# Layer ends of a hybrid decoder trunk: squares by halves, transposes by halves of the width, last copies on two engines

### Which function is being tuned?

```python
def rms_norm(x, g):
    xf = x.astype(jnp.float32)
    y = xf * lax.rsqrt(jnp.mean(xf * xf, axis=-1, keepdims=True) + EPS)
    return (y * g.astype(jnp.float32)).astype(x.dtype)
...
    for layer in range(DEPTH):
        i = layer // 2
        h = rms_norm(x, norm_mix_g[layer])
        if layer % 2 == 0:
            mix = even_mixer(h, ab_w_in[i], ...)     # h @ w_in, two attentions, @ w_out
        else:
            mix = odd_mixer(h, c_w_in[i], ...)       # h @ w_in with 16 forget-gate columns, attention, @ w_out
        x = x + mix
        h = rms_norm(x, norm_ffn_g[layer])
        x = x + hier_moe(h, ...)                     # top 2 of 16 experts: silu(h@gate) * (h@up) @ down
    return x
```

### What does the change do?

The squares of layer 0 stay as they are. Those at the start of layer 1 become four of half width: two read the accumulators of the second block of tokens, the other two the copied x_sb of the first. The two halves are added in VectorE's first step of the root. The normed tokens go to the second half of qk_flat (rooted) and no longer to hn, over which the high part lies. The four groups are transposed and scaled in the order first half of the width of both blocks, then second half, and what reads hT waits for one half at a time: the high part, the forget product and the first unit's product. VectorE's copies of the last two accumulators in layer 0 wait for the squares that read them. Behind the last layer ScalarE copies the last two accumulators, VectorE the first two.

```diff
--- before.py
+++ after.py
@@ -79,6 +79,7 @@
 STEPS = 2 * UNITS
 SCALE = HD ** -0.5
 ROOTS_EVEN = 5
+BY_HALF = (0, 2, 1, 3)
 
 
 
@@ -109,7 +110,7 @@
         self.scores_psum = shared["scores_psum"]
         self.exp_done = shared["exp_done"]
 
-        self.squared = sem("squared")
+        self.squared = shared["squared"]
         self.sumsq_psum = sem("sumsq_psum")
         self.root_done = sem("root_done")
         self.root_spread = sem("root_spread")
@@ -273,6 +274,7 @@
         last_quads = sb("last_quads", [P, LAYERS], I32)
 
         qk_flat = qkT[:, :, :].rearrange("p a b -> p (a b)")
+        rooted = qk_flat[:, NT * D:].rearrange("p (t d) -> p t d", t=NT)
         xT = work[0][:, :].rearrange("p (s h t) -> p s h t", s=SUB, h=2)
         sig = work[1][:, :]
         hid = sig
@@ -306,6 +308,7 @@
         lam_sums = sem("lam_sums")
         lam_exp = sem("lam_exp")
         out_stored = sem("out_stored")
+        rest_out = sem("rest_out")
         wout_loaded = sem("wout_loaded")
 
         logits_psum = sem("logits_psum")
@@ -320,7 +323,7 @@
         tokens_low_made = sem("tokens_low_made")
         rank_psum = sem("rank_psum")
         shared = {name: sem(name) for name in (
-            "rsq_in", "rsq_guess", "hn_ready", "w_high", "w_low",
+            "squared", "rsq_in", "rsq_guess", "hn_ready", "w_high", "w_low",
             "out_psum", "x_mixed", "ht_psum", "ht_ready",
             "proj_psum", "proj_out", "o_psum", "o_ready", "scores_psum", "exp_done")}
         layers = []
@@ -373,6 +376,19 @@
 
             names = ("mix", "qk") + (("sub",) if layer == 0 else ()) + ("ffn0", "ffn1")
             return names.index(which) + 1 + ROOTS_EVEN * layer
+
+        def squares_by(layer, which):
+
+            counts = (("mix", NT if layer == 0 else 2 * NT), ("ffn0", 2), ("ffn1", 2))
+            n = 3 * NT * layer
+            for name, count in counts:
+                n += count
+                if name == which:
+                    return n
+
+        def scattered_all(quad, q):
+
+            return quad * (4 * QUAD) + (4 * (QUAD - 1) + q + 1)
 
         def place(k, u):
 
@@ -519,7 +535,10 @@
                         sp.wait_ge(s.unit_used[u], last_quad * USES[u] + USES[u])
                         load_win(layer + 1, u)
             for q in range(4):
-                sp.wait_ge(layers[-1].moe_out, q + 1)
+                if q < 2:
+                    sp.wait_ge(layers[-1].moe_out, q + 1)
+                else:
+                    sp.wait_ge(rest_out, q - 1)
                 t, h = q // 2, q % 2
                 sp.dma_start(out[0, t * P:(t + 1) * P, HALF * h:HALF * (h + 1)],
                              x_sb[:, t, HALF * h:HALF * (h + 1)]).then_inc(out_stored, 16)
@@ -692,15 +711,12 @@
                 for t in range(NT):
                     if layer == 0:
                         act.wait_ge(x_loaded, 16 * NT)
-                    else:
-                        act.wait_ge(layers[layer - 1].moe_out, 2 * (t + 1))
-                    sum_squares(s, t)
-                root_guess(s, roots_before(layer, "mix"), P, 0, NT)
+                        sum_squares(s, t)
+                root_guess(s, roots_before(layer, "mix"), P, 0, NT, 1.0 if layer == 0 else 1.0 / D)
                 if not whole(layer, 0):
                     weights_high(layer, 0)
-                act.wait_ge(s.ht_psum, 8 * layer + 4)
-                act.wait_ge(s.ht_ready, 8 * layer + 4)
                 for h in range(2):
+                    act.wait_ge(s.ht_ready, 8 * layer + 2 * (h + 1))
                     part = slice(SUB * h, SUB * (h + 1))
                     act.activation(h_high[:, part, :], hT[:, part, :], ACT.Copy
                                    ).then_inc(tokens_high, 1)
@@ -769,7 +785,19 @@
                         leave_gathered(after)
                         act.wait_ge(*used(s, quad, k, 5))
                         act.activation(y, Y[:, :], ACT.Copy).then_inc(s.y_out, 1)
-
+                for q in (2, 3):
+                    act.wait_ge(s.scattered, scattered_all(last_quad, q))
+                    if layer + 1 == LAYERS:
+                        act.activation(x_sb[:, 1, HALF * (q - 2):HALF * (q - 1)], ACC[q][:, :],
+                                       ACT.Copy).then_inc(rest_out, 1)
+                        continue
+                    act.activation(qk_flat[:, HALF * q:HALF * (q + 1)], ACC[q][:, :], ACT.Square,
+                                   accum_out=ssq[:, q:q + 1]).then_inc(squares_summed, 1)
+                for q in range(2 if layer + 1 < LAYERS else 0):
+                    act.wait_ge(s.moe_out, q + 1)
+                    act.activation(qk_flat[:, HALF * q:HALF * (q + 1)],
+                                   x_sb[:, 0, HALF * q:HALF * (q + 1)], ACT.Square,
+                                   accum_out=ssq[:, q:q + 1]).then_inc(squares_summed, 1)
 
 
         @block.vector
@@ -806,7 +834,8 @@
                 s = layers[layer]
                 for g in groups:
                     t, h = g // 2, g % 2
-                    dve.wait_ge(s.ht_psum, 8 * layer + 4 * n + g + 1)
+                    place_of_g = g if n else BY_HALF.index(g)
+                    dve.wait_ge(s.ht_psum, 8 * layer + 4 * n + place_of_g + 1)
                     tt(hT[:, SUB * h:SUB * (h + 1), P * t:P * (t + 1)],
                        bank[first_bank + g][:, :].rearrange("p (c t) -> p c t", c=SUB),
                        gains(table, layer, h, P), ALU.mult).then_inc(s.ht_ready, 1)
@@ -814,15 +843,25 @@
             def mix_norm(layer):
 
                 s = layers[layer]
-                dve.wait_ge(squares_summed, 3 * NT * layer + NT)
-                own(root(s, roots_before(layer, "mix"), ssq[:, 0:NT], P, 0, NT, D))
+                dve.wait_ge(squares_summed, squares_by(layer, "mix"))
+                if layer == 0:
+                    own(root(s, roots_before(layer, "mix"), ssq[:, 0:NT], P, 0, NT, D))
+                else:
+                    xs, ys, tmp = root_x[:, 0:NT], root_y[:, 0:NT], root_t[:, 0:NT]
+                    halves = ssq[:, :].rearrange("p (t h) -> p h t", h=2)
+                    stt(xs, halves[:, 0, :], D * EPS, halves[:, 1, :], ALU.add, ALU.add
+                        ).then_inc(s.rsq_in, 1)
+                    dve.wait_ge(s.rsq_guess, roots_before(layer, "mix"))
+                    own(stt(tmp, xs, -0.5 / D, ys, ALU.mult, ALU.mult))
+                    own(tt(tmp, tmp, ys, ALU.mult))
+                    own(stt(ys, tmp, 1.5, ys, ALU.add, ALU.mult))
                 for t in range(NT):
-                    ts(hn[:, t, :], x_sb[:, t, :], root_y[:, t:t + 1], None, ALU.mult
+                    ts(rooted[:, t, :], x_sb[:, t, :], root_y[:, t:t + 1], None, ALU.mult
                        ).then_inc(s.hn_ready, 1)
                 dve.wait_ge(first_gains, FIRST_GAINS)
                 if layer > 0:
                     dve.wait_ge(gains_loaded, GAINS)
-                leave_transposed(layer, 0, gain_mix, range(4), 2)
+                leave_transposed(layer, 0, gain_mix, BY_HALF, 2)
 
             def mixed_and_normed(layer):
 
@@ -835,7 +874,7 @@
 
                 def norm(t):
                     xs, ys, tmp = root_x[:, t:t + 1], root_y[:, t:t + 1], root_t[:, t:t + 1]
-                    dve.wait_ge(squares_summed, 3 * NT * layer + NT + 2 * (t + 1))
+                    dve.wait_ge(squares_summed, squares_by(layer, f"ffn{t}"))
                     stt(xs, ssq[:, 2 * t:2 * t + 1], D * EPS, ssq[:, 2 * t + 1:2 * t + 2], ALU.add,
                         ALU.add).then_inc(s.rsq_in, 1)
                     dve.wait_ge(s.rsq_guess, roots_before(layer, f"ffn{t}"))
@@ -1193,9 +1232,10 @@
                         nc.vector.tensor_copy(giveT[k % 2][:, :], GATE[:, 0:T]
                                               ).then_inc(s.giveT_ready, 1)
                         make_give(layer, turns(quad, k + 1))
-                for q in range(4):
-
-                    dve.wait_ge(s.scattered, last_quad * (4 * QUAD) + (4 * (QUAD - 1) + q + 1))
+                for q in range(4 if layer + 1 < LAYERS else 2):
+                    dve.wait_ge(s.scattered, scattered_all(last_quad, q))
+                    if q >= 2:
+                        dve.wait_ge(squares_summed, squares_by(layer, "ffn1") + q - 1)
                     nc.vector.tensor_copy(x_sb[:, q // 2, HALF * (q % 2):HALF * (q % 2 + 1)],
                                           ACC[q][:, :]).then_inc(s.moe_out, 1)
 
@@ -1216,7 +1256,7 @@
                         pe.wait_ge(s.x_mixed, 4 * layer + g + 1)
                     for c in range(SUB):
                         last = nc.tensor.transpose(bank[first_bank + g][:, P * c:P * (c + 1)],
-                                                   by_chunk((hn, x_sb)[n], t, h, c), ident[:, :])
+                                                   by_chunk((rooted, x_sb)[n], t, h, c), ident[:, :])
                     last.then_inc(s.ht_psum, 1)
 
             def scores(layer, j):
@@ -1330,13 +1370,14 @@
```

(10 more changed lines are left out.)

### What did one profiled run look like?

One profiled execution on the slowest core, in us unless ns is written; L12 is line 12 of the kernel. 1 busy time (PEld: TensorE's weight loads), 2 busy tenths in 40 slices (PEclk: granted clock), 3 DMA queues, 4 the chain that ended last, 5 costly groups with the idle time before them and its releaser, 6 DMA issues.

```text
span 1194.1 us, 13832 instructions
## 1 busy us (share of the span) xinstructions
PE 1134.8 (95%) x5646; PEld 523.8 (44%) x5646; DVE 431.7 (36%) x768; ACT 173.1 (15%) x338; POOL 8.1 (1%) x36
## 2 busy tenths in 40 slices
PE   6997999999999999999889989999999999999997
PEld 5984443333333333333379854433333333333332
DVE  4645243232222332232276571533222323322223
ACT  3416200000000000000044161100000000000000
POOL 2000000000000000000000000000000000000000
PEclk9999999999999999999999999999999999999999
DMA  9678259999999999999995382799999999999996
GB/s 359 175 294 319 104 225 425 429 428 428 429 429 428 429 428 428 429 429 429 415 353 189 143 338 85 314 428 429 426 429 428 429 429 429 428 428 428 429 429 267
DMA packets 53903, 439.28 MB, mean 368 GB/s; under 512 B 14192, under 2 KB 14192, under 8 KB 29296
## 3 DMA queue, kind: packets, MB, share of 16 engines
q1 hardware_dynamic: 53872, 438.85, 88.8%
HBM read 437.79 MB, written 1.05 MB: 367 GB/s over the span
## 4 chain that ended last, share of the span: by engine, by line
PE 84%; DMA 8%; DVE 4%; ACT 2%; issue 1%; SPq 1%; another core or an unknown queue 0%; DVEq 0%; ACTq 0%
PE bank L1493 49%; PE bank L1390 8%; PE bank L1430 5%; PE bank L1472 4%; PE bank L1505 4%; DMA ring<-in_moe_w_gate 4%; DMA ring<-in_moe_w_up 4%; PE bank L1385 3%; PE bank L1537 1%; PE bank L1481 1%; PE bank L1307 1%; PE bank L1218 1%; PE bank L1530 1%; PE bank L1400 1%; PE bank L1258 1%
## 5 line engine op out<-in xcount | busy, mean ns | idle before, releaser
L1493 PE MATMUL bank<-ring,work 128*64 128x512 f32 x2304 | 510.8, 594 | 11.1 <-DVE work L1190 6.3
L1493 PEld LDWEIGHTS bank<-ring,work 128*64 128x64 f32 x2304 | 161.6, 137 | 343.2 <-issue 327.3
L1180 DVE TENSOR_SCALAR work<-work 128x512 f32<-128x512 f32 x32 | 13.6, 426 | 456.2 <-ACT work L768 456.2
L1182 DVE RECIPROCAL work<-work 128x512 f32<-128x512 f32 x32 | 107.3, 3353 | 1.1
L771 ACT ACTIVATE attention<-bank 128x512 f32<-128x512 f32 x32 | 19.1, 597 | 531.2 <-PE bank L1493 531.2
L1472 PE MATMUL bank<-x_sb,root_y 128*64 128x512 f32 x272 | 65.6, 604 | 2.2 <-DVE root_y L1074 2.2
L1187 DVE TENSOR_TENSOR work<-bank,work 128x512 f32<-128x512 f32 x32 | 22.1, 691 | 113.1 <-PE bank L1493 113.1
L1493 PE MATMUL bank<-ring_over_qk,work 128*64 128x512 f32 x256 | 57.7, 593 | 2.5 <-DMA ring_over_qk<-in_moe_w_gate 2.5
L1493 PE MATMUL bank<-ring_over_v,work 128*64 128x512 f32 x256 | 57.6, 592 | 0.0
L1493 PE MATMUL bank<-ring_spare,work 128*64 128x512 f32 x256 | 57.6, 592 | 0.0
L1430 PE MATMUL bank<-ring,hn 128*128 128x512 f32 x128 | 55.7, 594 | 1.2 <-ACT hn L684 0.7
(11 more groups left out here) (218 smaller groups left out, 936.6 us busy)
## 6 DMA issues: line engine op xcount, KB each, us to landing
ring<-in_moe_w_gate SPq DMA_DIRECT2D x48, 2048.0 KB, 27.0
ring<-in_moe_w_up SPq DMA_DIRECT2D x48, 2048.0 KB, 29.1
ring<-in_moe_w_down SPq DMA_DIRECT2D x48, 2048.0 KB, 27.6
ring_over_qk<-in_moe_w_gate SPq DMA_DIRECT2D x16, 2048.0 KB, 30.3
ring_over_v<-in_moe_w_up SPq DMA_DIRECT2D x16, 2048.0 KB, 30.1
ring_spare<-in_moe_w_down SPq DMA_DIRECT2D x16, 2048.0 KB, 30.8
ring<-in_ab_w_in SPq DMA_DIRECT2D x12, 1024.0 KB, 14.1
ring<-in_c_w_in SPq DMA_DIRECT2D x12, 1024.0 KB, 14.5
```

The lines of the kernel that those rows point to most:

```text
L1182: nc.vector.reciprocal(sig, sig).then_inc(s.gate_step, 1)
L1493: last = mm(b[SLOTS * half:SLOTS * (half + 1), :], left(h, k), expert_rhs(slot, k, half), start=(h == 0 and k == 0), stop=(h == 1 and k == ...
```

### What were the times without the change?

| what | value |
|---|---|
| median of 3 runs | 1200.9 us |
| lowest and highest run | 1196.27 and 1200.99 us |
| the profiled execution: its own time | 1195.83 us |
| the profiled execution: its span in the trace | 1194.1 us |
| TensorE busy | 1134.8 us (95%) |
| VectorE busy | 431.7 us (36%) |
| ScalarE busy | 173.1 us (15%) |
| bytes moved, mean rate | 439.28 MB, 368 GB/s |
| chain that ended last: PE, DMA, DVE, ACT | 84%, 8%, 4%, 2% |

### Did it help?

About level: a run takes 0.31% less time than it did.

| | before | after |
|---|---|---|
| median of 12 runs each | 1198.61 us | 1195.13 us |
| lowest and highest run | 1195.83 and 1201.15 us | 1193.35 and 1196.99 us |
| profiled execution, its span | 1195.83 us, 1194.1 us | 1195.60 us, 1193.9 us |

The ratio after to before is 0.9969, with a 95% interval of 0.9958 to 0.9979: about 3.7 us faster, at least 2.5 and at most 5.0. In a second series of twelve runs the changed kernel had a median of 1194.99 us and a ratio of 0.9972 (0.9958 to 0.9986). The forecast was 1.5 us. The two profiled executions differ by 0.2 us only, so two spans side by side do not show the gain; it has to be found stretch by stretch.

A forecast was written before the change was run, and what follows sets the result against it. The prediction took TensorE and the transfers as nearly always busy in the expert loops, outside the change. Savings of 0.8 + 0.35 + 0.3, about 1.5 us of 1200.9, gave 1199.4 us, with an 80% range of 1194.9 to 1201.8.

The forecast's parts named there:

- Start, forecast 0.8 us: Start of layer 0: scaling the width's first half first lets the first projection begin at once, about 0.8 us less.
- The overlap: Start of layer 0: the product on unrounded tokens works off its first four chunks while the last half is scaled.
- the price: Start of layer 0: TensorE idles 0.83 us between last transpose and first projection; about 0.8 us of it saved.
- the carrying through: After the start: the saving should last, as the transfer queue is half idle ahead of the expert loops and released by TensorE.
- waits for weights: Strongest way to the other side: late squares outweigh earlier transposes and later weight waits absorb the early start, ending at 1201.9 us.
- Boundary, forecast 0.35 us: Between the layers: squares cost 0.3 us more, the forget product can start about 0.65 us earlier; net about 0.35 us less.
- The squares: Between the layers, ScalarE: four half-width squares at about 0.75 us each with read end near 602.3, not 602.0; 0.3 us lost.
- The forget product: Behind the layer boundary's transposes: no longer waits for the last scaling, so can start about 0.65 us earlier.
- End, forecast 0.3 us: Kernel end: with ScalarE taking the last two copies, the last copy ends and last store leaves about 0.3 us earlier.
- the forecast of 1199.4 us: Whole kernel: 1199.4 us from 1200.9, no difference by the 0.5% bound; chance 0.88 within 0.5%, 0.09 faster, 0.03 slower.

### Why the gain was 3.7 us where 1.5 were forecast

Most of the gain is not a shorter chain but TensorE running at half its rate less often. The old start left TensorE idle for 0.83 us ahead of its first projection, and in about half of the executions it then ran at half its rate until about 19 us: the first 64 products took 16.20 us and not 14.05, and the kernel 2.2 us more. That is about 1.1 us of the mean, an estimate. With only that idle place filled the kernel took 0.12% less (0 to 0.24%), 1.4 us. A shorter chain is shown at the layer boundary alone, 0.95 us. A third part, up to 1.3 us, goes with runs of the old kernel at a lower mean clock; what ends them is open.

- **Start, forecast 0.8 us.** The forecast said that the first four chunks can be multiplied while the last half is scaled, that this saves the idle time, and that the saved start carries through. The overlap held: what follows the first 64 products began at 27.49 and not 28.34 us. Two steps failed. The first is the price, the idle time by its length alone: the one profile at hand had a full-rate start, and the forecast put the half-rate start at nothing. The second is the carrying through. When the expert loop of layer 0 began, two profiles of the changed kernel stood at 173.23 and 173.59 us and one with the start alone at 173.31, the old kernel at 172.63 and 172.85 after a full-rate start and at 175.40 after a half-rate one. So the 0.85 us was gone, and not by waits for weights, which the forecast named as its danger: between the first projection and the expert loop these kernels lost 0.6 to 1.4 us against the old one. In the first of these profiles TensorE ran for most of 8 us at half its clock in the router, in the second the attention took longer. With the idle place put back and all else changed, the six fastest runs took 1193.5 to 1194.7 us, and the six fastest of the changed kernel 1193.4 to 1194.8. What the new start is worth is that it avoids the half-rate start.
- **Does the idle time bring the half rate about?** Of six profiles that keep the idle place three had it, of five without it none did, though one of these lost 0.6 us. In one call 15 of 23 runs of the old kernel were in slower groups, 2.3 us above the rest at a mean clock of 0.994 and 2.6 at 0.991, and of 11 with the idle place filled none was. With the idle place put back into the changed kernel 4 of 12 runs lay above 1198 us, against 1 of 24 without it. This supports it well and leaves a doubt: the interval of the filled kernel ends at no change, with the idle place put back the median rose by 0.5 us only, and idle time was not told apart from the work that filled it. The start alone was 1.6 us faster (0.2 to 2.9).
- **Boundary, forecast 0.35 us, measured about 0.95.** From the first copy to the first projection's third block three profiles before took 17.58, 17.35 and 17.60 us, two after 16.53 and 16.61. Two terms were mis-sized. The squares were to lose 0.3 us and gained 0.32, because a half-width square was priced at 0.75 us with its read and followed the last after 0.57 to 0.61. The forget product was to start 0.65 us earlier and came 1.0 us sooner behind the transposes. In the trace of before the transposes end at 607.77, which is modelled, and the product waited 0.78 us beyond that; after, it began 0.2 us ahead of their modelled end. A wait of 0.31 us for the low part, not forecast, gave a third of that back. That the boundary alone is faster could not be shown by its time: its ratio was 0.9989 with an interval up to 1.0002. The shares of squares and order are from the traces only, as neither was run by itself.
- **End, forecast 0.3 us, measured nothing.** The last copy ended 0.5 us sooner behind the first and the last store was issued 0.17 us sooner, but from the first copy to the end took 5.21 and 5.25 us with the change and 5.18 to 5.25 without. What decides the landing of that store was not tried.
- **Runs at a lower clock.** The mean granted clock was 0.991 or less in 29 of 63 runs of the old kernel and in none of 24 of the changed one. Without the 29 the mean of the old kernel is 1197.51 us and not 1198.83, so that 2.3 of the 3.6 us between the means is left. The two groups overlap with the half-rate starts, so 1.3 us is an upper bound. With the start or the boundary changed alone 2 of 12 runs were at that clock, with the idle place filled 5 of 11. No such run was profiled; where it loses its time and which part of the change ends it is not shown.
- **The sum.** About 1.1 for the half-rate starts, 0.95 for the boundary and up to 1.3 for the lower clock are up to 3.4 of the measured 3.7 us (2.5 to 5.0), with nothing for the early start itself. The first and the last are estimates from counts of runs. The median forecast for before, 1200.9, came from three runs, and twelve gave 1198.6; the forecast of 1199.4 us was too high by that as well.

Adding large products to both routers did not close the gap: the two kernels still differed by 3.5 us. Half-clock stretches remained there, so this does not clear the router.

The Trainium skill, "TensorE: Matmul & The Clock Gate", Part 1, says that "the default state is throttled, and activity releases the throttle", and that the window in which it looks at activity is free-running and "doesn't reset when your kernel starts". The two start rates agree with the first: 6 products in 2 us at first, 11 later. That one program started at either rate, with the same idle time ahead (0.83 us in both), fits the second and does not prove it.

### What carries over to other kernels?

Where TensorE has just begun to work, an idle place can cost more than its length (here 0.83 us of it, and 2.2 us in about half of the executions); fill it, or let the work behind it start on the half of its input that is ready. Follow a saving to the next long stage before counting it: here 0.85 us saved at the start was gone at the expert loop. Look at the runs one by one, with their mean granted clock, as a median over two groups hides both. Before pricing a change, profile the kernel two or three times and cut the spans at fixed places: here equal programs differed by 2.2 us at the start and by 2.2 us in a router, and one pair of profiles showed 0.2 us of a gain of 3.7. Price small instructions by the distance between their starts, and take the start of a following product from the weight loads, not from a modelled end.

### What did the runs show of the hardware?

- At the start the granted clock reads 1.00 while the products run at about half rate (6 and not 11 in 2 us, from 16 to 18 us). At the layer boundary, in the attention and in the routers the same column does fall, to as low as 0.50 in a stretch of 4 us. The Trainium skill, "TensorE: Matmul & The Clock Gate", section "Seeing it yourself", warns that such clock events in a trace have been "observed to be unreliable"; here the count of products decides.
- Where the half-clock stretch falls differs between executions and between kernels: in layer 0 at the attention in the first profile of before (0.67 in 108 to 112 us), at the router in the first of after (0.58 and 0.56 in 160 to 168 us), and with the start alone at the router too (0.61 and 0.53).
- A half-width square on ScalarE from an accumulator took 0.60 us and from x_sb 0.63, and with the read of its sum each cost 0.57 to 0.61 us of ScalarE's time in a row.
- A 128x512 product of 128 by 128 weights in float32 took 0.94 us at full clock (1.88 us for two). In the expert loop, with 64 columns of weights to a product, 32 records took 6.87 us; at two records to a product, as in the first case, that is 0.43 us for one.
